# The input projection: a stage of its own, or head pair by head pair between the attention steps

## What was changed

There are now 8 projection jobs, one for each head pair, of 384 columns (q, k and v of that pair). Job 0 is done tile by tile in the norm stage, three tiles behind the transposes. Job j + 1 is done tile by tile inside pair j, at the steps that the tables LATE and EARLY name; job 7 is the last. All jobs but the first accumulate in the one PSUM bank 7, and the products with v go to bank 6 alone (before: 6 and 7 in turn). ScalarE reads all projected tiles; GpSimd squares q and k, and in the DF pairs also makes the low part of the next weights. In DF and CA pairs the logits of the two heads are issued alternately, product by product. The loops over pairs are written out. The load of w_out is issued once the last job is projected.

```diff
-            with pe.Fori(0, CH) as c:
-                for h in range(2):
-                    pe.wait_ge(w_lo, c * 2 + (h + 1))
...
-                        last = split_product(psum[:, t, :],
...
+        LATE = [{3: 0, 5: 1, 6: 2, 8: 3, 9: 4, 11: 5, 12: 6, 14: 7},
+                {-1: 0, 1: 1, 3: 2, 5: 3, 7: 4, 9: 5, 11: 6, 12: 7},
+                *[{-1: 0, 0: 1, 1: 3}] * DF_PAIRS,
+                {-1: 0, 0: 1}, {}]
+        EARLY = [{}, {}, *[{1: 2, 2: 4, 3: 5, 4: 6, 5: 7}] * DF_PAIRS,
+                 {2: 2, 3: 3, 5: 4, 6: 5, 8: 6, 9: 7}, {}]
...
+            def project(job, t):
+
+                if job:
+                    pe.wait_ge(pj_act, job * T + t)
+                elif t >= 4:
+                    pe.wait_ge(pj_act, t - 3)
+                if t == 0:
+                    pe.wait_ge(w_lo, 3 * job + 3)
+                q = slice(t * P, (t + 1) * P)
+                split_product(psum[:, 7 if job else 4 + t % 4, 0:QKV3],
+                              [(aT_hi[:, k, q], aT_lo[:, k, q], w_hi_r[:, k, :], w_lo_r[:, k, :]) for k in range(KD)],
+                              start=True, stop=True).then_inc(pj_ready, 1)
...
+            for t in range(T + 3):
+                if t < T:
...
+                    transpose_tile(a_buf[:, t % 2, :], 2 * (t % 2)).then_inc(n_tp, 1)
+                if t >= 3:
...
+                    project(0, t - 3)
...
-            def df_pair(p, after):
+            def df_pair(p):
+                late(DF.first + p, -1)
                 wait_qk(DF, p)
                 for s in range(T + 2):
                     if s >= 2:
                         transpose_weights(DF, p, s - 2, work[:, 2 * ((s - 2) % 3), :])
+                    early(DF.first + p, s)
                     if s < T:
-                        logits_of(DF, p, 2 * s)
-                        logits_of(DF, p, 2 * s + 1)
+                        logits_of_both(DF, p, s)
                     if s == T:
-                        transpose_next(DF, p, after)
+                        transpose_next(DF, p)
                     if s >= 2:
                         result_of(DF, p, s - 2)
-
-            with pe.Fori(0, DF.pairs - 1) as p:
-                df_pair(p, (DF, p + 1))
-            df_pair(DF.pairs - 1, (CA, 0))
+                    late(DF.first + p, s)
...
+            def logits_of_both(a, p, t):
...
+                    for i, (lhs, rhs) in enumerate(((qT_hi, kT_hi), (qT_hi, kT_lo), (qT_lo, kT_hi))):
+                        for m in range(2):
+                            rows = slice(HEAD * m, HEAD * (m + 1))
+                            last = pe.matmul(psum[:, 2 * m + c // BANK, 0:w], lhs[rows, q], rhs[rows, k],
+                                             start=i == 0, stop=i == 2)
...
+            def read_projection(job, t):
+                bank = 7 if job else 4 + t % 4
+                act.wait_ge(pj_ready, job * T + (t + 1))
+                act.copy(qk[:, t, :], psum[:, bank, 0:2 * P])
+                act.copy(v_of[job % 2][:, t, :], psum[:, bank, 2 * P:QKV3]).then_inc(pj_act, 1)
...
+                    if s in (7, 8):
+                        for n in ((0, 1) if s == 7 else (2,)):
+                            low_w(pool, j + 2, n)
...
-            sp.wait_ge(DFS["merged_ready"], DF.pairs * DF.results)
-            sp.dma_start(w_out_in, w_out[0].rearrange("(k p) n -> p k n", p=P)).then_inc(s_wout, 16)
+            sp.wait_ge(pj_ready, LAST_JOB * T)
+            sp.dma_start(w_out_in[:, :, :], w_out[0].rearrange("(k p) n -> p k n", p=P)).then_inc(s_wout, 16)
```

More of the change, by code:

```diff
@@ L154, in hybrid_block @@
[L154 to L163, removed]
+        work = part(38912, 6, S)
+        a_buf = part(38912, 2, D)
+        norm_junk = part(38912 + 2 * D, D)
@@ new lines, in hybrid_block @@
+        pt_sb = part(45056, 2, BANK)
+        df_bias = [part(46080 + 1536 * i, S) for i in range(2)]
+        ca_bias = [[part(46080 + 1280 * i + CA_W * m, CA_W) for m in range(2)] for i in range(2)]
+        squares = part(48640, 2, 2 * P)
+        t5_sb = part(46080, T5_LINE + 1)[0:NH]
+        ca_sb = part(47232, CA_LINE + 1)[0:NH]
+        lines_in = part(48000, T5_BUCKETS + 2 * CLIP + 1)[0:NH]
+        lam_in = part(48289, 4 * HEAD)
+        lam_junk = part(48545, HEAD)
+        w_out_in = whole("w_out_in", 0, KD, D)
@@ L329, in hybrid_block, with __init__ @@
         class Plan:
-            def __init__(self, kind, s, q, k, v, o, pairs):
-                self.kind, self.s, self.q, self.k, self.v, self.o, self.pairs = kind, s, q, k, v, o, pairs
+            def __init__(self, kind, first, s, q, k, v, o, pairs):
+                self.kind, self.first, self.s, self.q, self.k, self.v, self.o = kind, first, s, q, k, v, o
+                self.pairs = pairs
                 self.units = 2 * T
@@ L387, in _, with load_w @@
         def _(sp):
+            w_in_k = w_in[0].rearrange("(k p) n -> p k n", p=P)
+            def load_w(job):
+                a, p = PAIRS[job]
+                for n, first in enumerate((a.q, a.k, a.v)):
+                    sp.dma_start(w_raw(job, n), w_in_k[:, :, first + p * P:first + (p + 1) * P]).then_inc(w_landed, 16)
             for i in range(4):
@@ L449, in _, with load_bias @@
-            sp.wait_ge(CAS["o_read"], 2 + CA.pairs * CA.results)
+            sp.wait_ge(s_lines, 2)
+            sp.dma_start(t5_line[:, 0:T5_LINE], t5_sb[:, 0:T5_LINE]).then_inc(s_lines_out, 16)
+            sp.dma_start(ca_line[:, 0:CA_LINE], ca_sb[:, 0:CA_LINE]).then_inc(s_lines_out, 16)
+            sp.wait_ge(n_a, T)
+            load_w(1)
+            def load_bias(a, line, p, tiles):
+                for m, tile in enumerate(tiles):
+                    src = bass.AP(line.tensor, (p * len(tiles) + m) * line.shape[1], [[1, P], [1, tile.shape[1]]])
+                    sp.dma_start(tile, src).then_inc(a.s["bias_landed"], 16)
@@ new lines, in _ @@
+            sp.wait_ge(s_lines_out, 32)
+            sp.wait_ge(s_lam, 2)
+            load_bias(DF, t5_line, 0, [df_bias[0]])
+            sp.wait_ge(DFS["bias_landed"], 16)
+            load_bias(DF, t5_line, 1, [df_bias[1]])
+            for job in range(2, LAST_JOB):
+                sp.wait_ge(w_lo, 3 * job)
+                load_w(job)
+                if SB_JOBS + 2 <= job:
+                    sp.wait_ge(DFS["z_read"], (job - SB_JOBS - 1) * DF.units + 2)
+                    if job < DF_JOBS:
+                        load_bias(DF, t5_line, job - SB_JOBS, [df_bias[(job - SB_JOBS) % 2]])
+                    else:
+                        load_bias(CA, ca_line, job - DF_JOBS, ca_bias[job - DF_JOBS])
@@ L466, in _ @@
             sp.wait_ge(c_acc, 4 + 2 * T)
[L467 to L471, removed]
+            for u in range(UNITS):
                 load_unit(u, 0)
@@ L565, in transpose_qk @@
-            def transpose_qk(a, p):
-                pe.wait_ge(a.s["staged"], p * 2 + 2)
-                for stage, first, done in ((q_stage, 0, "q_tp"), (k_stage, 2, "k_tp")):
-                    for t in range(T):
-                        last = pe.transpose(psum[:, first + t // 4, (t % 4) * P:(t % 4 + 1) * P], stage[:, t, :],
-                                            ident[:, :])
+            def project(job, t):
[9 more added lines that the diff above has]
+                              start=True, stop=True).then_inc(pj_ready, 1)
@@ new lines, in transpose_qk @@
+            def transpose_qk(a, p):
+                job = a.first + p
+                pe.wait_ge(pj_act, (job + 1) * T)
+                if a is not SB:
+                    pe.wait_ge(qk_normed, 2 * (job - SB_JOBS) + 2)
+                for n, first, done in ((0, 0, "q_tp"), (1, 2, "k_tp")):
+                    for t in range(T):
+                        last = pe.transpose(psum[:, first + t // 4, (t % 4) * P:(t % 4 + 1) * P],
+                                            qk[:, t, n * P:(n + 1) * P], ident[:, :])
@@ L615, in result_of @@
                 first, n = a.keys(a.tile(r))
-                width = 2 * HEAD
+                v = v_of[(a.first + p) % 2]
                 groups = a.groups(r)
+                if a is not SB and p == 0 and r == 0:
+                    before_a = PAIRS[a.first - 1][0]
+                    pe.wait_ge(before_a.s["o_read"], 1 + before_a.pairs * before_a.results)
                 pe.wait_ge(a.s["o_read"], p * a.results + (r + 1))
@@ L643, in sb_pair @@
                         transpose_weights(SB, p, s - 2, work[:, (s - 2) % 2, :])
-            with pe.Fori(0, SB.pairs - 1) as p:
-                sb_pair(p, (SB, p + 1))
-            sb_pair(SB.pairs - 1, (DF, 0))
-            pe.wait_ge(SBS["o_read"], 2 + SB.pairs * SB.results)
-            def df_pair(p, after):
+            for p in range(SB.pairs):
+                sb_pair(p)
+            def df_pair(p):
+                late(DF.first + p, -1)
                 wait_qk(DF, p)
@@ L672, in ca_pair @@
                         transpose_weights(CA, p, s - 2, work[:, (s - 2) % 4, :])
-                    if s < CA.units:
```

(146 more changed lines are left out.)

430 lines of the change are left out of this document (202 added, 228 removed).

## The program it belongs to

```python
a = rmsnorm(h, attn_norm)                       # (1024, 1024)
proj = a @ w_in                                 # w_in is 1024 x 3072: q, k, v of all heads
sb, df, ca = split(proj)                        # 2, 4 and 2 pairs of 64-wide heads
ya = stick_breaking_attention(qa, ka, va)       # no norm of q and k
yd = differential_attention(rmsnorm(qd), rmsnorm(kd), vd, t5_bias, lam)
yc = chunked_rel_attention(rmsnorm(qc), rmsnorm(kc), vc, rel_bias)
h = h + concat(ya, yd, yc) @ w_out
h = h + hierarchical_moe(rmsnorm(h))            # 32 experts
```

## Baseline

| | |
|---|---|
| time, median of 3 runs | 1635.32 us (1633.55 to 1635.36) |
| the profiled execution: its own time, its span | 1638.3 us, 1636.5 us |
| PE busy in the span | 1412.7 us (86%) |
| DVE, ACT, POOL busy | 1018.0, 819.2, 393.0 us (62%, 50%, 24%) |
| mean granted TensorE clock | 0.888 |
| projection, the 1152 matmuls of the chain | 38.28 to 301.15 us |
| attention | to about 760 us |

### Its profile

The page is one execution under the profiler, slowest core; times in us unless marked ns, Lnnn a source line. Parts: engine busy times, 40 slices in busy tenths (PEclk is TensorE's granted clock), DMA queues, the critical chain, the costliest instruction groups (busy, mean ns, idle before and its releaser), DMA issues.

```text
span 1636.5 us, 20665 instructions
## 1 busy us (share of the span) xinstructions
PE 1412.7 (86%) x6764; PEld 1167.7 (71%) x6764; DVE 1018.0 (62%) x1271; ACT 819.2 (50%) x934; POOL 393.0 (24%) x338
## 2 busy tenths in 40 slices
PE   4999999797787777998995499999999999989980
PEld 3888888576676666777884387777877778777760
DVE  6111111386877777343445687888888888888864
ACT  5111110486754443453112276777777777777750
POOL 5100000111523223200100132433444333344320
PEclk7999999777876777769997699999999999999995
DMA  5011111000000010032004389999999999999957
GB/s 176 27 51 51 51 51 38 13 1 1 1 1 13 13 29 1 1 120 104 39 38 180 112 290 338 358 353 351 361 358 361 365 359 373 369 344 372 362 208 313
DMA packets 69376, 284.27 MB, mean 174 GB/s; under 512 B 14548, under 2 KB 14804, under 8 KB 51420
## 3 DMA queue, kind: packets, MB, share of 16 engines
q1 hardware_dynamic: 57948, 262.79, 43.6%
q0 software_dynamic: 10224, 16.80, 2.9%
q10 hardware_dynamic: 1168, 4.23, 0.6%
HBM read 277.46 MB, written 26.77 MB: 186 GB/s over the span
## 4 chain that ended last, share of the span: by engine, by line
PE 51%; issue 15%; DMA 14%; DVE 10%; ACT 6%; POOL 2%; SPq 0%; POOLq 0%; DVEq 0%; ACTq 0%
PE psum L539 41%; DMA arena<-in_expert_w_gate_dram 10%; PE psum L624 4%; ACT unit_hi_w L1032 3%; DVE xT_lo L1542 2%; PE psum L609 2%; DVE unit_lo_w L1453 2%; PE psum L520 1%; DMA arena<-y_rows 1%; DVE arena L1232 1%; DMA w_out_in<-in_w_out_dram 1%; PE psum L714 1%; POOL arena L1662 1%; DMA arena<-in_expert_w_down_dram 1%; POOL qk_rstd L1652 1%
## 5 line engine op out<-in xcount | busy, mean ns | idle before, releaser
L1453 DVE TENSOR_TENSOR unit_lo_w<-arena,unit_hi_w 128x2048 fp32r<-128x2048 f32 x210 | 478.3, 2288 | 112.9 <-ACT unit_hi_w L1032 112.3
L1032 ACT CAST unit_hi_w<-arena 128x2048 fp32r<-128x2048 f32 x210 | 401.4, 1913 | 157.1 <-DMA arena<-in_expert_w_down_dram 82.6
L539 PE MATMUL psum<-unit_hi_w,xT_hi 128*128 128x512 f32 x560 | 224.1, 400 | 35.8 <-DVE xT_lo L1542 33.4
L539 PE MATMUL psum<-unit_hi_w,xT_lo 128*128 128x512 f32 x560 | 220.3, 393 | 0.0
L539 PE MATMUL psum<-unit_lo_w,xT_hi 128*128 128x512 f32 x560 | 220.0, 393 | 0.0
L624 PE MATMUL psum<-arena 128*128 128x128 f32 (+1 forms) x816 | 148.1, 338 | 19.9 <-ACT arena L879 17.3
L624 PEld LDWEIGHTS psum<-arena 128*128 128x128 f32 x816 | 126.6, 237 | 46.3 <-issue 23.8
L539 PE MATMUL psum<-w_in_hi,aT_hi 128*128 128x512 f32 x384 | 150.2, 391 | 3.8 <-DVE aT_lo L1113 3.8
L539 PEld LDWEIGHTS psum<-unit_hi_w,xT_hi 128*128 128x128 f32 x560 | 106.4, 190 | 64.0 <-issue 42.6
L1758 POOL DMA_INDIRECT arena<-f_rows,tok_col x36 | 76.5, 2126 | 306.5 <-issue 281.0
L539 PE MATMUL psum<-w_in_hi,aT_lo 128*128 128x512 f32 x384 | 149.9, 390 | 0.0
(11 more groups left out here) (197 smaller groups left out, 2508.4 us busy)
## 6 DMA issues: line engine op xcount, KB each, us to landing
arena<-in_expert_w_gate_dram SPq DMA_DIRECT2D x70, 1024.0 KB, 7.1
arena<-in_expert_w_up_dram SPq DMA_DIRECT2D x70, 1024.0 KB, 6.9
arena<-in_expert_w_down_dram SPq DMA_DIRECT2D x70, 1024.0 KB, 7.6
arena<-in_w_in_dram SPq DMA_DIRECT2D x12, 1024.0 KB, 5.1
arena<-y_rows SPq DMA_DIRECT2D x8, 1024.0 KB, 10.2
arena<-in_x_dram SPq DMA_DIRECT2D x8, 512.0 KB, 5.6
w_out_in<-in_w_out_dram SPq DMA_DIRECT2D x1, 4096.0 KB, 14.1
arena<-in_x_dram SPq DMA_DIRECT2D x2, 2048.0 KB, 10.7
```

The lines of the kernel that those rows point to most:

```text
L539: last = pe.matmul(out, lhs, rhs, start=start and n == 0, stop=stop and n == 3 * len(pairs) - 1)
L1032: act.copy(unit_hi_w[u][:, :, :], unit_in[u]).then_inc(unit_hi, 1)
L1453: dve.tensor_tensor(unit_lo_w[u][:, :, :], unit_in[u], unit_hi_w[u][:, :, :].bitcast(F32), ALU.subtract) \
```

## A guess before measuring

TensorE was to set the pace: 430 us at full clock, 462 at 0.93, plus 50 before attention, 28 of waits and 40 for the last pair, ending attention at 580 instead of 761; hence 1455 us, between 1400 and 1530.

## On the chip

Faster: a run takes 6.7% less time than it did.

| | before | after |
|---|---|---|
| time, median | 1635.34 us | 1525.04 us (1523.24 to 1529.46) |
| ratio, 95% interval | | 0.9329 [0.9304, 0.9354] |
| profiled execution: its own time, its span | 1638.3, 1636.5 us | 1523.24, 1521.5 us |
| mean granted TensorE clock | 0.888 | 0.95 |

The kernel is 110 us faster, where 180 us were forecast; 1525 us lies inside the range of 1400 to 1530, near its upper end.

A forecast was written before the change was run, and what follows sets the result against it.

The forecast's parts named there:

- attention ends: End of attention: 50 + 462 + 28 + 40 = 580 us instead of 761, 180 us less.
- the rest: The kernel outside the forecast attention stretch: keeps its time, giving 1455 us in all.
- TensorE runs attention largely at the lower clock, and the denser work lifts it to about 0.93: Attention: clock 0.77 in a stick-breaking, 0.73 in a differential pair; at about 0.93, 430 us of work take 462 us.
- An SB pair has 32 us of TensorE work at full clock, with the projection 65: Each of two stick-breaking pairs: 41.92 us busy at clock 0.77, about 32 us at full clock; a projection job adds 33.
- VectorE and ScalarE are below 38 us busy a pair and stay below TensorE: Attention pairs: these engines, below 38 us busy, gain some 8 us of work and do not set the pace.
- A DF pair has 27 us, with the projection 60: Each of four differential pairs: 36.91 us busy at clock 0.73, about 27 us at full clock; a projection job adds 33.
- The first CA pair has 60 us with the projection, like a DF pair: First chunked pair: 60 us of TensorE work at full clock, the same as each of four differential pairs.
- Job 0 hides mostly in the norm stage, attention starts near 50 us: Norm stage: its tiles leave TensorE idle for job 0, about 33 us at full clock; attention started at 301 us before.
- The last pair takes 40 us, since it no longer stands behind the 14.12 us load of w_out: Last chunked pair, end of attention: no projection in it and no wait behind that load, 40 us.
- 4 us of waits a pair, 28 us for seven: First seven attention pairs: waits on single PSUM banks, ScalarE's reads and GpSimd's low parts, 28 us in all.

## Review

### Why the prediction had the direction right, and the gain too large

**The main cause.** The kernel went from 1635.3 to 1525.0 us because a stage of 263 us, in which TensorE worked alone, is gone, and because attention, which took over seven eighths of its matmuls, pays only about half of their price. Attention starts 235 us earlier and is 123 us longer for 234 us of added work at full clock.

The other half, 111 us, is paid mostly by the clock: it was 0.73 of full speed in attention before and is 0.96 now, and TensorE's busy time grew by only 133 us where the work is 234. Of these 101 us, 15 belong to the alternating order of the logits: with the two heads' logits issued one after the other again, TensorE was busy for 522 us in attention instead of 507, and attention took 4 us more. That leaves 86 us for the clock; by an estimate from the rows, the 374 us of busy time before, at 0.73, would be 284 us at 0.96, 90 us less. The rest is filled waits: with the logits one after the other TensorE's idle time fell by 21 us, from 80 to 59, and the alternating order gives 11 of them back.

That the matmuls themselves lift the clock was shown from both sides. With 1 matmul a tile instead of 24 in the kernel after, attention took 447 us at a clock of 0.79, with 12 it took 478 us at 0.94, with 24 it takes 577 us at 0.96: the first 107 us of work cost 30 us, the next 117 us cost 99. Over both steps TensorE's idle time fell from 108 to 70 us, so seen from this side 38 of the 95 us not paid are filled waits and 57 are shorter busy time. And in the kernel before, 384 useless matmuls of 128 rows in the DF pairs, 65 us at full clock, lengthened these pairs by only 20 us (186.7 to 206.9 us), with the clock up from 0.73 to 0.97 and TensorE's idle time down from 40 to 24 us.

**Point by point**, with the forecast in terms of the span:

| step of the prediction | forecast | measured |
|---|---|---|
| attention starts (job 0 hides in the norm stage) | about 50 us | 68.4 us |
| two SB pairs (65 us each at full clock, over 0.93, and 4 us of waits) | 148 us | 182.4 us |
| four DF pairs (60 us each, likewise) | 274 us | 266.8 us |
| first CA pair, likewise | 68.5 us | 74.2 us |
| last CA pair | 40 us | 53.7 us |
| attention ends | 580 us | 645.5 us |
| the rest | unchanged | 3 us shorter |

- *TensorE runs attention largely at the lower clock, and the denser work lifts it to about 0.93.* Right: 0.96. The reason given, density, was not the whole of it. Useless matmuls of 64 rows in the kernel before kept TensorE busy for 92% of the DF intervals and left the clock at 0.69; the kernel took 1705.8 us. With 128 rows in the same places it took 1656.0 us at 0.97 there. The projection's matmuls have 128 rows; jobs of 64-row matmuls were not run.
- *An SB pair has 32 us of TensorE work at full clock, with the projection 65.* This is the term that failed most, 34 us for the two. The 41.92 us of busy time were read from a stretch of 53 us that was taken for a pair; a pair lasts 70.5 and 77.1 us, with 57.8 and 61.3 us busy. Times the clock of its own row that is 40 and 47 us, not 32. With these the same sum gives 82 and 90 us (an estimate), where 94.7 and 87.7 were measured. The first pair has 16.1 us of idle time instead of 4, 6.2 of them in one wait for the low part of the next weights, which VectorE makes. Nor is TensorE alone the bound there: with 1 matmul a tile the SB intervals still took 76.6 and 78.0 us, and with 12 a tile, at a clock of 0.85 and 0.94, they took 79.9 and 78.1, so they could not have come to the 74 us forecast for each. What holds them near 77 us was not isolated; reading the projected tiles one step later on ScalarE changed nothing (1525.1 us).
- *VectorE and ScalarE are below 38 us busy a pair and stay below TensorE.* The 38 us come from the same short stretch: over whole SB pairs they were busy for 50 to 55 us before and for 57 to 63 us after. They did stay below TensorE's 79 and 81 us, but with less room than was read.
- *A DF pair has 27 us, with the projection 60.* Right: here the stretch of 47 us was a whole pair. That the total also came close, 274 us forecast against 266.8, is partly luck: the clock was 0.98 and not 0.93, and TensorE idled 7 us a pair and not 4.
- *The first CA pair has 60 us with the projection, like a DF pair.* No row stood behind it. Before, the interval had 52.9 us busy at 0.74, 39 us of work, which with the projection makes 72. It took 74.2 us against 68.5 forecast; the clock of 1.00 instead of 0.93 covered a part of the missing work.
- *Job 0 hides mostly in the norm stage, attention starts near 50 us.* It did not hide, and this misses by 18 us: the norm stage let the projection start at 38.3 us before, and attention starts 30 us behind that now. The chain goes through the load of the first weights, which landed at 14.7 us, through ScalarE's high and VectorE's low parts, to the first projected tile at 29.0 us; from there TensorE works without a break, to 67.7 us. The 33 us of job 0 were counted rightly and placed too early.
- *The last pair takes 40 us, since it no longer stands behind the 14.12 us load of w_out.* 14 us too low. The interval went from 60.2 to 53.7 us. The load could not have given 14 us back: TensorE idled only 5.3 us of the 60.2, and 54.9 us busy at 0.77 are 42 us of work, more than the 40 forecast. In the kernel after it is busy for 40.9 us and idle for 12.8, 10.4 of them in waits for ScalarE's copies of the transposed weights. There is no projection in it, and the clock is 0.87. The load late again, alone, was not tried.
- *4 us of waits a pair, 28 us for seven.* Too small: TensorE idled 57 us in these seven intervals. The clock of 0.96 over attention instead of 0.93 gave part of it back.

All seven pairs and the last together miss by 47 us, the start by 18. The other 5 us lie behind attention, 3.5 of them because the sum took 761 us as its end before, where the first transposes for the output projection start at 757.5.

### What to carry to other kernels

Where a tuned pipeline leaves TensorE at its lower clock, work of another stage moved into it can cost far less than its own length, but here only until the clock was up: look at the granted clock of the stretch, and price what comes behind that point nearly in full (99 us for 117 here). Separate what the clock gives from waits that are filled, by TensorE's idle time in the same rows. Before pricing a pair, find where the pair begins and ends by an instruction that occurs once in it; a round stretch that looks like a period can be three quarters of one. Leave out the added work in steps (1, 12, 24 matmuls a tile) to see where its price changes.

### What the runs showed of the hardware that was not expected

- The clock depended on the rows of the matmuls and not only on how busy TensorE was: 384 added matmuls of 384 columns gave 0.69 with 64 rows (92% busy) and 0.97 with 128 rows (88% busy), in the same places of the same kernel. With 64 rows behind the logits, in a variant with one PSUM bank for the products with v, it rose a little, from 0.68 to 0.77. The last CA pair before shows the low clock under full occupation too: in one stretch of it TensorE was busy for 21 of 21 us at 0.52.
- Giving up one of two PSUM banks for the products with v, in the kernel before, cost 43 us (1679.1 against 1636.1 us), with 59 us of new waits of TensorE for VectorE; the change also has one bank, but reads it first in VectorE's step, and there TensorE waited 5.1 us for that read in all. With 1 projection matmul a tile instead of 24 it waited 16.7 us, so the early read is not the whole reason; it was not tried alone.
